# Hybrid SSD and attention encoder layer: a chunk's forward-scan products gathered in one group ahead of four product units

## What was changed

The scan's TensorE work of slots 1, 2 and 3 is issued all in slot 1, in the same order as before; slots 2, 3 and 4 then have a projection unit alone. On ScalarE the copy of quarter 2 moves to slot 1 and that of quarter 3 to slot 2. On VectorE slot 1 holds `choose` 1, the forward state's share of y, `choose` 2 and the first half of the next state ahead of the `finish` of the chunk before and the skip coefficients; what was in slot 3 comes in slot 2.

```diff
@@ -1290,10 +1290,8 @@
                     decays(n, 1)
                     products(n)
                     state_part(n, 0)
-                elif part == 2:
                     decays(n, 2)
                     add_state(n, 0)
-                elif part == 3:
                     decays(n, 3)
                     add_state(n, 1)
                     state_part(n, 1)
@@ -1384,8 +1382,11 @@
                     copy_decays(n, 0)
                     if n:
                         norm(n - 1)
-                elif part in (1, 2, 3):
-                    copy_decays(n, part)
+                elif part == 1:
+                    copy_decays(n, 1)
+                    copy_decays(n, 2)
+                elif part == 2:
+                    copy_decays(n, 3)
                 if part == 3:
                     exponentials(n)
                 if unit.n + 1 < len(units) and unit.turn < 2:
@@ -1568,14 +1569,13 @@
                         gated(n - 1)
                 elif part == 1:
                     choose(n, 1)
+                    state_part(n, 0)
+                    choose(n, 2)
+                    next_state(n, 0)
                     if n:
                         finish(n - 1)
                     skip_part(n)
-                    state_part(n, 0)
                 elif part == 2:
-                    choose(n, 2)
-                    next_state(n, 0)
-                elif part == 3:
                     choose(n, 3)
                     next_state(n, 1)
                     state_part(n, 1)
```

## The computation

```python
def ssd_scan(x, dt_raw, b_mat, c_mat, a_log, dt_bias):
    ...
    acum = jnp.cumsum(ac, axis=2)
    seg = acum[:, :, :, None] - acum[:, :, None, :]
    lmat = jnp.exp(jnp.where(tril, seg, -jnp.inf))
    cb = jnp.einsum('bclgn,bcsgn->bclsg', cc, bc)
    y_diag = jnp.einsum('bclsge,bcsgep->bclgep', cb[..., None] * lmat, xc)
    states = jnp.einsum('bcsgn,bcsgep->bcgepn', bc, decay_to_end[..., None] * xc)
    ...  # states_in: the states carried over the chunks
    y_off = jnp.einsum('bclgn,bcgepn->bclgep', cc, states_in) * jnp.exp(acum)[..., None]
    return (y_diag + y_off).reshape(bsz, s_len, h, p)
```

## Where the time went without the edit

| | |
|---|---|
| time, median of 3 runs | 3639.6 us (3636.52 to 3642.2) |
| profiled execution | 3648.34 us, span 3646.4 us |
| granted TensorE clock, mean | 0.987 of full speed |
| PE busy | 3538.9 us (97%) |
| DVE / ACT / POOL busy | 2057.5 us (56%) / 1441.4 us (40%) / 1490.2 us (41%) |
| predicated copies of the forward scan, L1475 | 96, 734 ns each |
| copies of decays, L1350 | 96, 583 ns each |
| first and last decay product, L1220 | 1244.9 us, 2213.9 us |

### Its profile

The page is one execution under the profiler, slowest core; times in us unless marked ns, Lnnn a source line. Parts: engine busy times, 40 slices in busy tenths (PEclk is TensorE's granted clock), DMA queues, the critical chain, the costliest instruction groups (busy, mean ns, idle before and its releaser), DMA issues. The chain is left out here.

```text
span 3646.4 us, 57063 instructions
## 1 busy us (share of the span) xinstructions
PE 3538.9 (97%) x20917; PEld 2814.8 (77%) x20917; DVE 2057.5 (56%) x4182; ACT 1441.4 (40%) x3713; POOL 1490.2 (41%) x1366
## 2 busy tenths in 40 slices
PE   6999999999999999899999999999999998999998
PEld 5887887887777677677777777888888887888887
DVE  2283056207727643455345535888888887655554
ACT  3122122312211133232433245888888884222222
POOL 4454444344435564666566653432433333000000
PEclk9999999999999999999999999999999999999999
DMA  4534343322337545334553445565554545444442
GB/s 167 176 98 139 121 147 95 126 94 76 114 125 256 196 148 194 125 127 136 164 191 115 145 131 149 131 153 135 135 138 120 142 128 188 164 150 159 163 153 98
DMA packets 366862, 520.81 MB, mean 143 GB/s; under 512 B 23244, under 2 KB 253204, under 8 KB 364564
## 3 DMA queue, kind: packets, MB, share of 16 engines
q1 hardware_dynamic: 330131, 402.15, 35.1%
q0 software_dynamic: 27072, 94.39, 8.6%
q10 hardware_dynamic: 9408, 20.97, 1.6%
HBM read 333.52 MB, written 183.89 MB: 142 GB/s over the span
## 5 line engine op out<-in xcount | busy, mean ns | idle before, releaser
L1939 ACT ACTIVATE attn_p_sb<-attn_p_sb,attn_o_sb 128x256 f32<-128x256 f32 (+1 forms) x1152 | 532.9, 466 | 96.9 <-DVE attn_o_sb L1985 96.9
L1985 DVE CUSTOM_DVE_ANT_0 attn_p_sb<-attn_s_ps,shared_rows 128x256 f32<-128x256 f32 (+1 forms) x1152 | 376.9, 375 | 21.9 <-PE attn_s_ps L1869 15.6
L1198 PE MATMUL late_out<-h_hi,shared_rounded 128*128 128x512 f32 x1152 | 304.8, 417 | 1.7 <-PEq L209 1.7
L531 DVE SCALAR_TENSOR_TENSOR shared_space<-front_chan,front_consts,shared_space 128x1024 f32<-128x1024 f32 (+2 forms) x144 | 295.3, 2050 | 5.1
L1882 PE MATMUL attn_pt_ps<-ident,attn_p_sb 128*128 128x128 f32 x1920 | 273.5, 281 | 6.4 <-DVE attn_pt_sb L1997 5.4
L1198 PEld LDWEIGHTS late_out<-h_hi,shared_rounded 128*128 128x128 f32 x1152 | 218.5, 191 | 76.2 <-issue 28.5
L525 DVE TENSOR_SCALAR shared_space<-front_chan,front_consts 128x1024 f32<-128x1024 f32 (+2 forms) x36 | 53.9, 1496 | 373.5 <-ACT front_chan L399 373.5
L1882 PEld LDWEIGHTS attn_pt_ps<-ident,attn_p_sb 128*128 128x128 f32 x1920 | 205.2, 141 | 68.9 <-ACT attn_p_sb L1939 31.7
L1475 DVE COPY_PREDICATED late_m<-masks,late_seg 128x512 f32<-128x512 uint32 x96 | 70.5, 734 | 325.8 <-ACT late_m L1350 325.8
L1897 PE MATMUL attn_ot_ps<-attn_pt_sb,attn_v 128*64 128x128 f32 x3840 | 241.4, 276 | 0.0
L1897 PEld LDWEIGHTS attn_ot_ps<-attn_pt_sb,attn_v 128*64 128x64 f32 x3840 | 206.6, 137 | 24.1 <-issue 24.1
(11 more groups left out here) (252 smaller groups left out, 7978.1 us busy)
## 6 DMA issues: line engine op xcount, KB each, us to landing
front_w_raw<-w_in POOLq DMA_DIRECT2D x84, 512.0 KB, 4.1
shared_first_lanes<-s_o SPq DMA_DIRECT2D x24, 1584.0 KB, 6.5
s_o<-attn_o_sb SPq DMA_DIRECT2D x128, 264.0 KB, 3.3
late_xb<-s_xb SPq DMA_DIRECT2D x48, 640.0 KB, 5.9
shared_space<-w_in POOLq DMA_DIRECT2D x70, 256.0 KB, 3.8
shared_first_lanes<-w_in POOLq DMA_DIRECT2D x70, 256.0 KB, 4.4
s_zs<-shared_space SPq DMA_DIRECT2D x48, 256.0 KB, 2.0
s_v<-shared_space SPq DMA_DIRECT2D x48, 256.0 KB, 2.1
```

Of the source, the lines that this page charges most:

```text
L531: nc.vector.scalar_tensor_tensor(a, chan[n % 2][:, k:k + conv.tokens], consts[:, at:at + 1], a, ALU.mult, ALU.add).then_inc(sem["tap_done" ...
L1198: last = nc.tensor.matmul(out[u][:, :], w[s][:, k, :], h[:, k, half], start=first, stop=h is h_lo and k == KT - 1)
L1939: last = nc.scalar.activation(cut, cut, ACT.Exp, scale=-1.0, bias=o_sb[g // 4 % ring][:, g % 4, h, VW:OW], accum_out=o_sb[g // 4 % ring][: ...
L1985: last = nc.vector.tensor_tensor_reduce(out=p_sb[g % 6][:, h, 0:width], in0=s_ps[g % 4][h][:, 0:width], in1=mask[:, step.pattern.strip(ste ...
```

## Forecast, written ahead of the run

TensorE was taken to bound the forward scan. Waits of 4.5 us in each of 23 chunks, 104 us, against 18 us saved gave about +86 us; 3725 us was predicted, range 3695 to 3752 us.

## On the chip

Change in run time: +2.8%.

| | before | after |
|---|---|---|
| time, median | 3640.9 us (3636.52 to 3643.24, 4 runs) | 3740.38 us (3731.89 to 3746.81, 4 runs) |
| ratio after / before, 95% interval | | 1.0278 (1.0262 to 1.0294) |
| profiled execution, span | 3646.4 us | 3730.1 us |
| granted TensorE clock, mean | 0.987 | 0.981 |
| PE / DVE / ACT / POOL busy, us | 3538.9 / 2057.5 / 1441.4 / 1490.2 | 3563.9 / 2062.2 / 1444.3 / 1488.3 |

The kernel became 99.5 us slower with the same instructions in another order. The profiled executions lie 84 us apart, since the one before was above its median and the one after the fastest of its four; traces therefore show the shape of the loss, the medians its size.

The account below looks back on a forecast made before the run.

Parts of the forecast that it names:

- The copy comes late, and TensorE now waits for it: Ahead of the third quarter's decay product, TensorE idles about 3.3 us per chunk until the second quarter's predicated copy ends.
- The fourth quarter waits for VectorE: Ahead of the fourth quarter, TensorE waits another 1.0 us per chunk for VectorE, and some 0.2 us for the second state product.
- Two interruptions less save 18 us: Two fewer breaks in each chunk's projection stream save 2 x 0.37 us in 24 chunks, about 18 us.
- Idle time only, at full speed: In the scan's group, the added cost is TensorE waiting, 4.5 us in each of 23 chunks, 104 us; no slower clock counted.
- Nothing later gives the waits back: After the group, the following units and the diagonal find inputs ready as before, so the waits stay as new TensorE time.

## Review

### Why the prediction was right, and what it left out

The kernel became slower by 99.5 us (3640.9 to 3740.4 us); 3725 us, some 85 us more than before, had been predicted, with a range of 3695 to 3752 us. The main cause is a wait of TensorE, ahead of the third quarter's decay product, for a predicated copy that comes late (a chunk's decays are made in four quarters, each by a product on TensorE, a copy on ScalarE and a predicated copy on VectorE): the traces, 84 us apart, show 63 us of idle time there and some 25 us more in the products that ran at half clock behind it, against some 20 us that the projection units save. The sum had the wait and not the half clock; that it came so near is in part luck, as it put the idle time too high.

- *The copy comes late, and TensorE now waits for it.* Right, and the main cause. The third quarter's decay product may start only when the second quarter's predicated copy has ended. ScalarE makes the copy that it overwrites only behind the norm of the chunk before, with its activation table loads; before, a projection unit hid that, and the change put the third quarter's product where that unit had stood. Measured, the third quarter's product starts 5.63 us after the second quarter's in the mean of 23 chunks, just behind the predicated copy's end at 5.57 us; 5.6 us had been forecast. TensorE idles 63.1 us there, 2.7 us in each of 23 chunks, against 3.3 us forecast: its other work up to there was put at 2.3 us, and with no wait left (the norm moved) it takes 2.8 us in the median chunk. With the norm moved behind the copies and all else as changed, the kernel took 3655.9 us. Nearly the same move without the change took 3631.8 us, so the change then costs 24.2 us. Some 75 of the 99.5 us therefore come from the copy's place behind the norm: the wait and the half clock behind it.
- *The fourth quarter waits for VectorE.* Right, and small. About 1.2 us per chunk were forecast for it and the second state product. With the norm moved and so no late copy, the fourth quarter's product starts 2.03 us after the third's, where the third quarter's share took 0.97 us in its own slot before, and the rest of the group, with the second state product, takes 0.2 us more than before. With only the third quarter joined, and the fourth left in its own slot, the kernel was already 80 us slower: the second join is worth about 20 us.
- *Two interruptions less save 18 us.* Right in kind, and near in size. With the norm out of the way in both, the scan's groups are 1.86 us longer per chunk with the change (8.32 against 6.46 us, mean of 24), but the chunks only 0.99 us (41.41 against 40.42 us, from start to start over 23). The difference, 0.9 us per chunk, is an estimate of what the undisturbed units save, against 0.74 us forecast; waits elsewhere in the two kernels are in it too.
- *Idle time only, at full speed.* This is the term that was missing. The sum held waits of 104 us. Measured, TensorE idles 70.5 us in them: 63.1 ahead of the third quarter, 3.7 ahead of the fourth and 3.7 ahead of the second state product. But in 17 of 24 chunks its granted clock falls to 0.50 in the wait ahead of the third quarter or within 2.1 us behind it, and the products there run slower: the one for the next state takes 890 ns instead of 646 in the mean. Part of the loss so shows as busy time, not as idle time (PE busy rose by 25 us with the same matmuls). From the third quarter's product to the next unit the changed kernel takes 6.03 us, and 4.92 us with the norm moved and the clock up: 25 us over 23 chunks. With the wait filled by products that nobody needs, the clock stayed up in 19 of 24 chunks and the kernel was 15.5 us faster, at 3724.9 us. The waits that were put too high and the half clock that was left out have opposite signs, and so the sum's nearness to the measured time does not vouch for its terms. A wait that the sum priced at its own length costs that and the slow work behind it.
- *Nothing later gives the waits back.* Nearly right: a wait of the first state product for VectorE's gate step shrank from 6.4 to 0.2 us, and no new one of size appeared.

The Trainium skill, "TensorE: Matmul & The Clock Gate", section "HAM oscillation — how this bites in real kernels", describes a kernel in which every batch of matmuls starts at half clock because TensorE idled for its operands before it. This trace agrees, with a wait for VectorE's predicated copy and in most chunks, not all: in one of them the granted clock is 1.00 ahead of a 3.56 us idle stretch, 0.50 behind it, and 1.00 again from 1842 us on, after TensorE had been at work again since 1836.5 us.

What stays open: moving the norm alone made the old kernel 9.0 us faster (ratio 0.9976, 0.9965 to 0.9986). Its trace shows the waits of the decay products for the predicated copy gone (4.2 us before), and TensorE at half clock for some 20 us of the forward scan instead of 48 us. Most of the gain in the trace lies in the sixth and seventh chunk, 82.5 us together instead of 94.6 us. Whether the half clock accounts for it was not tested.

### What to carry to other kernels

Before work is gathered into one block on the busiest engine, find each place where that engine needs another's answer and the split had hidden the wait, and read when the other engine really answers: here the copy itself takes 0.6 us, but it starts over 4 us after its input, behind unrelated work in ScalarE's order. Then either move that work behind the answer, which here took 84 us off the changed kernel (3740.4 to 3655.9 us), or keep a unit of independent work between question and answer. And price an idle stretch of TensorE with the slow work that follows it, not by its length alone.

### What the runs showed of the hardware that was not expected

More work made the kernel faster: three needless 512-column products per chunk, put where TensorE would have idled, kept its clock at 2.4 GHz in 19 of 24 chunks instead of 6 and took the time from 3740.4 to 3724.9 us. With the clock at 1.2 GHz the two decay products of a quarter showed 0.80 us instead of 0.50, and the two records of a state product 2.07 instead of 1.1 us.
